# VectorE takes over the sums of a gated branch merge, directly behind its products

**Trace summary.** One profiled execution on the slowest core, in us unless ns is written; L12 is line 12 of the kernel. 1 busy time (PEld: TensorE's weight loads), 2 busy tenths in 40 slices (PEclk: granted clock), 3 DMA queues, 4 the chain that ended last, 5 costly groups with the idle time before them and its releaser, 6 DMA issues.

```text
span 1012.6 us, 19561 instructions
## 1 busy us (share of the span) xinstructions
PE 982.7 (97%) x7664; PEld 931.5 (92%) x7664; DVE 592.2 (58%) x870; ACT 520.7 (51%) x826; POOL 128.1 (13%) x106
## 2 busy tenths in 40 slices
PE   7999999999998999999989999999999899999997
PEld 5999888789997999999969998888999899999996
DVE  6556565346966655553465565744579656666443
ACT  4553754366466544454455437544754755454452
POOL 1000000002540222110000000000034212222010
PEclk9999999999999999999989999999999999999998
DMA  5874434246552655555545544344465536555551
GB/s 157 271 229 130 128 120 126 84 125 160 174 169 82 206 167 166 170 191 162 163 125 164 169 139 125 112 126 126 125 162 172 167 125 187 186 183 190 188 187 42
DMA packets 168523, 156.42 MB, mean 154 GB/s; under 512 B 9091, under 2 KB 167022, under 8 KB 168078
## 3 DMA queue, kind: packets, MB, share of 16 engines
q1 hardware_dynamic: 167598, 152.13, 48.7%
q10 hardware_dynamic: 672, 3.37, 1.0%
q0 software_dynamic: 192, 0.07, 0.0%
HBM read 154.50 MB, written 1.05 MB: 154 GB/s over the span
## 4 chain that ended last, share of the span: by engine, by line
PE 92%; DVE 4%; ACT 2%; issue 1%; DMA 1%; SPq 0%; DVEq 0%; ACTq 0%
PE banks L622 26%; PE banks L624 25%; PE banks L623 25%; PE banks L672 2%; PE banks L657 1%; PE banks L653 1%; PE banks L654 1%; PE banks L868 1%; DVE lo L1377 1%; PE banks L870 1%; ACT hi L1039 1%; PE banks L897 1%; PE banks L905 1%; DVE term L1648 1%; DMA xt<-in_x 1%
## 5 line engine op out<-in xcount | busy, mean ns | idle before, releaser
L622 PE MATMUL banks<-xh,hi 128*128 128x272 f32 (+1 forms) x1584 | 460.1, 290 | 2.4 <-DVE lo L1377 1.3
L1377 DVE TENSOR_TENSOR lo<-raw,hi 128x1024 fp32r<-128x1024 f32 (+1 forms) x290 | 356.4, 1232 | 174.8 <-ACT hi L1039 173.6
L624 PE MATMUL banks<-xh,lo 128*128 128x272 f32 (+1 forms) x1584 | 452.9, 286 | 0.0
L623 PE MATMUL banks<-xl,hi 128*128 128x272 f32 (+1 forms) x1584 | 452.8, 286 | 0.0
L1039 ACT ACTIVATE hi<-raw 128x1024 fp32r<-128x1024 f32 (+1 forms) x290 | 302.0, 1042 | 96.5 <-PE banks L624 58.0
L622 PEld LDWEIGHTS banks<-xh,hi 128*128 128x128 f32 x1584 | 298.5, 188 | 9.5 <-issue 6.6
L623 PEld LDWEIGHTS banks<-xl,hi 128*128 128x128 f32 x1584 | 298.0, 188 | 0.6
L624 PEld LDWEIGHTS banks<-xh,lo 128*128 128x128 f32 x1584 | 298.5, 188 | 0.0
L624 PE MATMUL banks<-ah,lo 128*128 128x272 f32 (+1 forms) x352 | 100.4, 285 | 0.0
L622 PE MATMUL banks<-ah,hi 128*128 128x272 f32 (+1 forms) x352 | 100.1, 284 | 0.0
L623 PE MATMUL banks<-al,hi 128*128 128x272 f32 (+1 forms) x352 | 99.9, 284 | 0.0
(11 more groups left out here) (252 smaller groups left out, 1176.4 us busy)
## 6 DMA issues: line engine op xcount, KB each, us to landing
raw<-in_w_in SPq DMA_DIRECT2D x54, 1024.0 KB, 5.2
raw<-in_ffn_w_gate SPq DMA_DIRECT2D x22, 1024.0 KB, 5.3
raw<-in_ffn_w_up SPq DMA_DIRECT2D x22, 1024.0 KB, 5.3
raw<-in_ffn_w_down SPq DMA_DIRECT2D x16, 1024.0 KB, 5.1
raw<-in_w_out SPq DMA_DIRECT2D x8, 1024.0 KB, 5.2
raw<-in_w_in SPq DMA_DIRECT2D x12, 512.0 KB, 4.4
raw<-in_w_branch SPq DMA_DIRECT2D x12, 512.0 KB, 5.6
raw<-in_ffn_w_down SPq DMA_DIRECT2D x8, 768.0 KB, 4.3
```

What stands on the lines that cost most here:

```text
L622: mm(dst, wh, mh, start=start, stop=False)
L623: mm(dst, wh, ml, start=False, stop=False)
L624: return mm(dst, wl, mh, start=False, stop=stop)
L1377: tt(lo[g % 2][:, 0:k, f], raw[g % 2][:, 0:k, f], hi[g % 2][:, 0:k, f].bitcast(F32), ALU.subtract).then_inc(lo_ready, 2 if g in G_MIX else 1)
```

**Old kernel.**

- median of 3 executions: 1014.35 us (1011.94 to 1016.44)
- the profiled execution, its own time: 1014.39 us
- its span in the trace: 1012.6 us
- mean granted TensorE clock: 0.991
- TensorE (PE) busy: 982.7 us, 97%
- VectorE (DVE) busy: 592.2 us, 58%
- ScalarE (ACT) busy: 520.7 us, 51%
- GpSimd (POOL) busy: 128.1 us, 13%, of it 31.3 us in the two-wide sums of the merge (L1780)
- chain that ended last: TensorE 92%, VectorE 4%, ScalarE 2%

**Reference program.**

```python
gates = jax.nn.sigmoid(merge_logits.reshape(b, l, N_BRANCH, D_MODEL) + b_merge.astype(F32))
branches = (y_sb, y_gla, y_ml, y_ret)
merged = gates[:, :, 0] * (branches[0] @ w_branch[0].astype(F32))
for n in range(1, N_BRANCH):
    merged = merged + gates[:, :, n] * (branches[n] @ w_branch[n].astype(F32))
mix_out = (merged @ w_out.astype(F32)).astype(h.dtype)
...
ffn_out = (jax.nn.silu(f @ ffn_w_gate) * (f @ ffn_w_up)) @ ffn_w_down
```

**Modification.** For all eight tiles VectorE forms both sums itself, right behind its two products, and signals `merge_step`; the buffer `half` goes, and GpSimd's `merge` is no longer called. The waits of ScalarE on the sum are one rule for all tiles. The `lo` of the weights moves behind the sums. The remainder `gathered_l` of tile `m` (for `m` below 6) moves from the step of tile `m+1` to the end of the step of tile `m`; those of tiles 6 and 7 are made in the step of tile 7.

```diff
-        (acc, half, term), end2 = tenants(e1 + 4 * 8 * T, [("acc", [P, 2, T], F32), ("half", [P, 2, T], F32),
-                                                           ("term", [P, 2, 4, T], F32)])
+        (acc, term), end2 = tenants(e1 + 4 * 8 * T, [("acc", [P, 2, T], F32), ("term", [P, 2, 4, T], F32)])
...
             def round_merged(l, m):
                 q0 = q_start(l)
-                act.wait_ge(*((merge_step[l], m + 1) if m < KT - 1 else (half_late[l], 2)))
+                act.wait_ge(merge_step[l], m + 1)
                 fn(gathered_h[:, m, q0:], acc[:, m % 2, q0:], ACT.Copy).then_inc(mh_ready[l], 1)
...
                 if m >= 2:
                     dve.wait_ge(merge_step[l], m - 1)
+                t = term[:, m % 2, :, q0:]
                 for pair in range(2):
                     dve.wait_ge(*((half_used, at + 1) if pair else (pair_done, l * KT + m + 1)))
                     n = slice(2 * pair, 2 * pair + 2)
-                    tt(term[:, m % 2, n, q0:], branch_banks[(2 * m + pair) % 3][:, :, 0:T - q0], by_branch[:, n, m, q0:], ALU.mult).then_inc(branch_free[l], 1)
+                    tt(t[:, n, :], branch_banks[(2 * m + pair) % 3][:, :, 0:T - q0], by_branch[:, n, m, q0:], ALU.mult).then_inc(branch_free[l], 1)
                 if m == KT - 1:
-                    last = term[:, m % 2, :, q0:]
-                    dve.wait_ge(branch_free[l], 2 * KT)
-                    tt(last[:, 0:2, :], last[:, 0:2, :], last[:, 2:4, :], ALU.add).then_inc(half_late[l], 1)
-                    rest_of_merged(l, m - 2)
-                    dve.wait_ge(half_late[l], 1)
-                    dve.wait_ge(ml_ready[l], KT - 2)
-                    tt(acc[:, m % 2, q0:], last[:, 0, :], last[:, 1, :], ALU.add).then_inc(half_late[l], 1)
-                else:
-                    rest_of_half(at + REST_AHEAD)
-                if m and m != KT - 2:
                     rest_of_merged(l, m - 1)
+                dve.wait_ge(branch_free[l], 2 * m + 2)
+                tt(t[:, 0:2, :], t[:, 0:2, :], t[:, 2:4, :], ALU.add).then_inc(half_ready[l], 1)
+                dve.wait_ge(half_ready[l], m + 1)
+                if m >= 2:
+                    dve.wait_ge(ml_ready[l], m - 1)
+                tt(acc[:, m % 2, q0:], t[:, 0, :], t[:, 1, :], ALU.add).then_inc(merge_step[l], 1)
                 if m == KT - 1:
                     rest_of_merged(l, m)
-                    rest_of_half(at + REST_AHEAD)
+                rest_of_half(at + REST_AHEAD)
+                if m < KT - 2:
+                    rest_of_merged(l, m)
...
-            def merge(l):
-
-                q0 = q_start(l)
-                for m in range(KT - 1):
-                    pool.wait_ge(branch_free[l], 2 * m + 2)
-                    if m:
-                        pool.wait_ge(merge_step[l], m)
-                    tt(half[:, :, q0:], term[:, m % 2, 0:2, q0:], term[:, m % 2, 2:4, q0:], ALU.add).then_inc(half_ready[l], 1)
-                    pool.wait_ge(half_ready[l], m + 1)
-                    if m >= 2:
-                        pool.wait_ge(ml_ready[l], m - 1)
-                    tt(acc[:, m % 2, q0:], half[:, 0, q0:], half[:, 1, q0:], ALU.add).then_inc(merge_step[l], 1)
-
...
             for l in range(DEPTH):
                 q0 = q_start(l)
-                merge(l)
                 sum_squares(l, 1, q0)
```

More of the change, by code:

```diff
@@ L439, in build @@
         names = """
-            rot_ready rot_free spread_ready spread_free half_late sq_summed
+            rot_ready rot_free spread_ready spread_free sq_summed
             silu_ready silu_scaled rstd_ready xn_ready xh_ready xl_ready post_scaled h_ready pad_set
@@ L446, in build @@
             ml_ready ah_ready al_ready turn_ready turn_free""".split()
-        (rot_ready, rot_free, spread_ready, spread_free, half_late,
+        (rot_ready, rot_free, spread_ready, spread_free,
          sq_summed, silu_ready, silu_scaled, rstd_ready, xn_ready, xh_ready, xl_ready, post_scaled, h_ready,
```

**After the run.** Change in run time: +2.2%.

| | before | after |
|---|---|---|
| median | 1014.28 us (1011.94 to 1016.44, 4 executions) | 1035.86 us (1034.18 to 1038.54, 4 executions) |
| span of the profiled execution | 1012.6 us | 1032.7 us |
| mean granted TensorE clock | 0.991 | 0.977 |

The kernel became slower: ratio 1.0216, 95% interval 1.0183 to 1.0249. The difference of the medians is 21.6 us, that of the two profiled spans 20.1 us.

The account below looks back on a forecast made before the run. TensorE was taken to bound the stage; a loop of 7.9 us per tile against 6.03 would delay it 9.6 us in layer 0 and about 11 in layer 1. 1014.4 + 20.6 = 1035 us, range 1027 to 1042.

Parts of the forecast that it names:

- TensorE sets the time where the change acts: First layer's merge: TensorE busy for all of the 42 us, so nothing is gained unless it waits less.
- VectorE's 5.5 us of work per tile: Merge, per tile: products 1.4, sums 1.2, two weight remainders 2.4, merged remainder 0.45 us; would still fit in 6.03.
- One turn of this loop: Merge, per tile: remainders, load, weight rounding, rounding of the sum and signals take 7.9 us against 6.03.
- The term that was too small: Half-megabyte weight load in the loop, estimated at about 4.4 us.
- The other terms together: Loop without load: merged remainder 0.44, weight remainder 1.22, weight rounding 1.06, rounding of the sum about 0.45, signals 0.3 us.
- TensorE's delay per layer: Layer 0: waits 9.0 us plus 0.6 at the output projection's start, 9.6; layer 1: about 11 us.
- six of 0.7 to 3.8 us: Layer 0 merge: TensorE waits 0.9, 0.7, 1.7, 0.7, 3.8 and 1.2 us for remainders and banks, 9.0 us.
- The other side: Merge: early loads and no GpSimd collisions keep the loop under 6 us; 1 us gained per layer, 1012 us; faster 0.03.

**Why the prediction was right.**

- That TensorE sets the time where the change acts, so that hardly anything can be gained there and the loss comes with new waits of TensorE, held. With VectorE making all sums but the merged remainders left in their old place the kernel took 1016.14 us, 1.0002 times the kernel before (0.9987 to 1.0017).
- That the sums themselves cost nothing held. VectorE's 5.5 us of work per tile was put against 6.03 us of TensorE's. Leaving out the larger sum, some 11 us of work in all, left the changed kernel at 1034.35 us, 1.0183 times the kernel before; with the sum in, it was 1.0216 times.
- **The main cause of the 21.6 us is the place of the merged remainder**, as forecast. Moved ahead by one tile's step, it makes VectorE wait for the rounding of the merged sum. ScalarE does that only behind the next logit tile and a weight rounding, which needs a load. The load in turn is issued only after a weight remainder that stands behind VectorE's previous such wait. The move alone, with GpSimd still making the sums, took 1036.53 us, 1.0202 times the kernel before; the changed kernel itself took 1035.86 us.
- That this is a loop through the load, and not just a bad wait of VectorE, was shown by cutting it elsewhere. With VectorE's list as changed, and ScalarE rounding each merged sum ahead of the next logit tile, the kernel took 1014.59 us. The turn fell from 8.3 us (mean of four) to 6.03 us, TensorE's own pace.
- One turn of this loop was forecast at 7.9 us and took 8.3. The term that was too small is the load: 4.4 us was assumed from issue to landing, and the four loads took 5.1 us on average, 5.3, 4.1, 5.1 and 6.1 us (248.63 to 253.90, 256.97 to 261.05, 264.12 to 269.17, 272.37 to 278.42); the first two are the half-megabyte loads that the estimate was for, mean 4.7 us, the later two move a whole megabyte each. The other terms together came out a little shorter than forecast.
- TensorE's delay per layer, forecast 9.6 and about 11 us, was 9.5 and 10.8 us. The sizes agree, but the make-up does not, and this step of the sum was wrong in its parts: it counted waits alone. The waits grew only by 6.6 and 7.0 us, and in the first layer they lay otherwise: six of 0.7 to 3.8 us were forecast, and the trace has five of 0.3 to 1.2 us and one of 4.47 us. No wait for a bank appears behind that one, though a last one of 1.2 us was forecast; during the slow stretch that followed, VectorE went on working.
- The rest of the delay, 2.9 and 3.7 us, is longer busy time of TensorE. Behind the longest wait of each layer the granted clock was 0.50 and matmuls started further apart (0.23 us instead of 0.13 for 272 columns); that makes about 1.5 us in the first layer and 2.8 us in the second. The remainder is about 0.2 us at each of six breaks per layer, beyond the wait itself. Over both layers waits were put 7.0 us too high (20.6 against 13.6) and 6.6 us of longer busy time were missed. The two errors cancelled, so that the forecast total came so close is in part luck.
- The Trainium skill's page "TensorE: Matmul & The Clock Gate", section "Wait — 56ns, not 53.3ns?", says that at the low clock level back-to-back matmuls of N columns start N / 1.2 GHz apart. For 272 columns that gives an estimate of 227 ns, and the trace of the changed kernel agrees (starts at 282.94, 283.17 and 283.40 us).
- The other side was priced with a merge that ends 1 us earlier per layer once GpSimd no longer collides with VectorE. Only about half a microsecond per layer of that is there. With all sums on VectorE and each merged sum rounded ahead of the next logit tile, TensorE reached the matmuls behind the projection's shared start 43.7 and 41.5 us after the first gate product, against 44.3 and 42.0 us in the kernel before. The times don't resolve such a gain: the two kernels that keep the new sums without the loop took 1.0002 and 0.9995 times the kernel before, each give or take 0.0015 or so. The collisions were real, a merged remainder taking 1.6 us beside GpSimd's sum and 0.43 us without, but they lay mostly in VectorE's slack.
- On these collisions the Trainium skill's page "SBUF — State Buffer", section "Who interferes with whom", says that a VectorE instruction with two SBUF inputs contends with a GpSimd instruction that reads SBUF, and that the ports the two engines share are an exclusive lock. The trace of the kernel before agrees: GpSimd's two-wide sum ran from 275.06 to 277.34, and a merged remainder that began at 276.03 ended at 277.64, 0.3 us behind it.

**What to carry to other kernels.**

An instruction of 0.4 us per tile cost some 10 us per layer here because its wait was moved. So, before an instruction with a wait goes up in a fixed list, write down what the engine it waits for must do first, and follow that back; if the chain comes home to an instruction behind the wait, the stage runs at the length of the loop per turn, here 8.3 us, whatever the engines' busy times say. Such a loop can be cut at another link than the one that closed it, here by letting the other engine do the awaited work before the one that depends on a load. Ask separately for each part of a change what it moves: here the part that the change was named after was neutral, and a reordering beside it made the whole loss.

**What the runs showed of the hardware.**

TensorE's waits can cost more than their length. In the changed kernel a wait of 4.47 us was followed by 3.0 us of busy matmuls at a granted clock of 0.50, while waits of 1.54 us in it and of 0.7 us in the kernel before left the clock at 1.00. The length of the wait alone does not tell. With only the remainders moved and GpSimd still making the sums, the 3 us behind a wait of 1.96 us ran at 0.54, and those behind a wait of 2.56 us one tile later at 1.00:

```profile
273.70:276.70 3.00, 2.99 (x14) 3.00 (x15) 2.30 (x3) 0.00 (x0) 1.75 (x1) 0.54 0.52 170
282.50:285.50 3.00, 2.96 (x23) 2.97 (x24) 1.74 (x2) 0.00 (x0) 2.27 (x1) 1.00 0.75 237
```

Nor is the slow stretch always equally long. In layer 1 of the changed kernel a wait of 4.10 us ended at 791.09 us, and the half clock lasted twice as long as behind the 4.47 us, to about 797 us. What decides this the runs don't show.

```profile
791.00:794.00 3.00, 2.91 (x13) 2.92 (x14) 2.93 (x6) 0.42 (x1) 0.00 (x0) 0.50 0.73 232
794.00:797.00 3.00, 3.00 (x16) 3.00 (x15) 2.93 (x6) 1.18 (x2) 0.00 (x0) 0.50 0.34 118
```
